# SSD stage of a hybrid decoder layer: projection weights kept as bf16 copies in DRAM, eight V units moved into the run-up, new orders of work

**Profile.** The page is one execution under the profiler, slowest core; times in us unless marked ns, Lnnn a source line. Parts: engine busy times, 40 slices in busy tenths (PEclk is TensorE's granted clock), DMA queues, the critical chain, the costliest instruction groups (busy, mean ns, idle before and its releaser), DMA issues.

```text
span 2744.5 us, 49671 instructions; the slowest of 8 cores (2731.4 to 2744.5 us)
## 1 busy us (share of the span) xinstructions
PE 2474.4 (90%) x14824; PEld 1275.8 (46%) x14824; DVE 1491.7 (54%) x2744; ACT 1525.6 (56%) x2966; POOL 1059.4 (39%) x1458
## 2 busy tenths in 40 slices
PE   2598878899989999999986998979998999999999
PEld 2344433455555544444543444435554554444444
DVE  1488864444433374756636887634444336564754
ACT  4476554787883362544526665568888435442532
POOL 5456655321115533344434554611111454333333
PEclk9799999999999999999997999989999999999999
DMA  8566655762212273544515333140000215443431
GB/s 195 84 98 115 113 95 121 198 127 41 70 59 73 69 217 95 174 146 131 154 47 88 60 56 65 44 139 17 17 9 24 93 55 168 136 144 96 141 116 54
DMA packets 101361, 270.62 MB, mean 99 GB/s; under 512 B 11584, under 2 KB 32192, under 8 KB 99888
## 3 DMA queue, kind: packets, MB, share of 16 engines
q1 hardware_dynamic: 70224, 195.55, 22.8%
q0 software_dynamic: 30880, 71.90, 17.1%
HBM read 309.28 MB, written 47.33 MB: 130 GB/s over the span
## 4 chain that ended last, share of the span: by engine, by line
PE 69%; DVE 9%; issue 7%; ACT 7%; DMA 3%; POOL 3%; POOLq 0%; DVEq 0%; ACTq 0%; SPq 0%
PE ps L114 62%; PE ps L117 4%; PE ps L121 4%; DVE accv L139 2%; DMA xt<-x 1%; DVE MT L127 1%; ACT agv L124 1%; DVE agv L139 1%; DMA wv<-w_v 1%; DMA wx<-w_xbc 1%; POOL actT L127 1%; ACT PT L124 1%; ACT junk L124 1%; POOL R L158 1%; ACT lnv L124 1%
## 5 line engine op out<-in xcount | busy, mean ns | idle before, releaser
L114 PE MATMUL ps<-hT,wup 128*128 128x512 bf16 x2816 | 616.3, 379 | 0.0
L139 DVE SCALAR_TENSOR_TENSOR agv<-ps,pfm_sb,agv 128x511 f32<-128x511 f32 x704 | 481.6, 742 | 53.7 <-ACT agv L124 39.1
L114 PEld LDWEIGHTS ps<-hT,wup 128*128 128x128 bf16 x2816 | 275.5, 98 | 327.8
L124 ACT ACTIVATE agv<-ps,pfm_sb 128x512 f32<-128x512 f32 x352 | 266.1, 777 | 261.2 <-POOL actT L127 166.0
L127 POOL TENSOR_TENSOR actT<-agv 128x512 bf16<-128x512 f32 x176 | 224.1, 1273 | 370.7 <-ACT agv L124 339.0
L124 ACT ACTIVATE PT<-ps 128x512 bf16<-128x512 f32 (+3 forms) x640 | 317.4, 531 | 67.9 <-PE ps L114 54.4
L114 PE MATMUL ps<-wdn,actT 128*128 128x512 bf16 x1408 | 309.3, 379 | 1.4 <-POOL actT L127 1.4
L127 POOL TENSOR_TENSOR x<-x,tb 128x512 f32<-128x512 f32 x128 | 162.5, 1270 | 322.1 <-DVE tb L127 322.1
L114 PE MATMUL ps<-hT,wqk 128*128 128x512 bf16 x1024 | 263.6, 384 | 15.2 <-POOLq L1917 14.1
L127 DVE TENSOR_TENSOR tb<-ps,gate_bc 128x512 f32<-128x512 f32 x128 | 88.4, 691 | 332.6 <-PE ps L114 332.6
L158 POOL TENSOR_SCALAR_AFFINE_SELECT PT<-PT 128x128 bf16<-128x128 bf16 x256 | 73.1, 295 | 499.5 <-ACT PT L124 496.1
(11 more groups left out here) (185 smaller groups left out, 3772.8 us busy)
## 6 DMA issues: line engine op xcount, KB each, us to landing
wup<-scr_wup SPq DMA_DIRECT2D x176, 512.0 KB, 4.3
wx<-w_xbc POOLq DMA_DIRECT2D x96, 256.0 KB, 4.7
x<-x SPq DMA_DIRECT2D x48, 512.0 KB, 4.3
y<-x SPq DMA_DIRECT2D x32, 512.0 KB, 5.5
scr_wup<-w_up POOLq DMA_DIRECT2D x22, 512.0 KB, 7.9
wdn<-scr_wdown SPq DMA_DIRECT2D x22, 512.0 KB, 5.5
scr_v<-vst SPq DMA_DIRECT2D x64, 132.0 KB, 2.9
vtok<-scr_v SPq DMA_DIRECT2D x8, 1056.0 KB, 15.1
```

The lines of the kernel that those rows point to most:

```text
L114: return NO_INST if self.h is None else self.h.matmul(out, lhsT=lhsT, rhs=rhs, start=start, stop=stop)
L124: return NO_INST if self.h is None else self.h.activation(out=out, in_=in_, func=func, **kw)
L139: return NO_INST if self.h is None else self.h.scalar_tensor_tensor(out=out, in0=in0, scalar=scalar, in1=in1, op0=op0, op1=op1)
```

**Old kernel.**

- time, median of 3 (lowest to highest): 2744.94 us (2744.0 to 2745.86)
- the profiled execution's own time: 2746.08 us
- span of its slowest core: 2744.5 us
- PE, DVE, ACT, POOL busy, share of the span: 90%, 54%, 56%, 39%
- SSD stage of the first sequence: about 80 to 435 us of the span
- SSD stage of the second sequence: about 1430 to 1765 us
- one pair in the second sequence, by two `ACT hinb` entries of the chain of waits: 1575.96 to 1612.97 us, 37.0 us
- loads of `wx`, issue to landing, shortest, median, longest: 3.5, 4.7, 33.0 us
- loads of half of `wv`, first sequence, second sequence (median): 15.3 us, 11.7 us
- TensorE clock granted, mean of the slowest core: 0.962 of full speed

**Computes.**

```python
proj = h @ w_in                                     # h: (2048, 1024) per sequence
q, k, v, z, xbc, dt = jnp.split(proj, [o1, o2, o3, o4, o5], axis=-1)
xbc = jax.nn.silu(causal_dwconv(xbc, conv_ssm_w, conv_ssm_b))       # 1536 channels, width 4
xs, bm, cm = jnp.split(xbc, [D_SSM, D_SSM + SSM_GROUPS * SSM_STATE], axis=-1)
y = ssd_chunked(xs * dt[..., None], dt * a, bm, cm)                 # scan over chunks
y = (y + xs * d_skip[:, None]) * jax.nn.silu(z)
y_ssm = rms_norm(y, ssm_norm_g)
y_attn = rms_norm(moba_attention(q, k, v), attn_norm_g)
x = x + gate1 * (jnp.concatenate([y_attn, y_ssm], axis=-1) @ w_out)
# then a ConvFFN: silu(g) * val of a width-3 conv over w_up, and w_down
```

**Patch.**

- On the first sequence SyncE's queue stores the bf16 tiles of the conv, z and V weights into three DRAM scratch tensors once they have landed in SBUF. From the thirteenth conv block on, and for all z and V weights of the second sequence, SyncE's queue loads them from there, with no conversion. Only the first two conv blocks of the second sequence are still issued by GpSimd, from the bf16 copy.
- On the first sequence GpSimd's queue loads a third conv block, the first half of V's weights and all z weights within the norm stage; those of V and z wait until the modulation matmuls have ended.
- Eight of the 32 V units come in the run-up, in banks of ring "M"; the eight pairs have 2, 2, 2, 2, 3, 3, 4, 6 of them, before 3, 3, 3, 3, 4, 4, 6, 6.
- The orders of all engines in run-up and pairs are new. The orders of ScalarE and VectorE are left out below.

```diff
@@ -309,25 +309,28 @@
     return [12 + 6 * p + k for k in range(6)] if p < 6 else [], 2 * p, [e for e in (2 * p + 2, 2 * p + 3) if e < 16]
 
 
-V_PAIR = [3, 3, 3, 3, 4, 4, 6, 6]
+V_START = 8
+V_PAIR = [2, 2, 2, 2, 3, 3, 4, 6]
 V_ALL = [(n % 16, n // 16) for n in range(32)]
 
-PE_START = "dt x0 x1 ct x2 a0 x3 a1 x4 a2 x5 a3 x6 x7 c0 x8 x9 c1 d00 d01 d02 x10 d03 d10 d11 x11 d12 d13"
-PE_PAIR = ("x0 c0 yo00 xt00 xt01 d01 yo01 x1 d00 v0 st00 st01 d02 d03 d11 yd00 yd01 x2 d10 z00 d12 c1 v1 d13 "
-            "xt10 x3 yo11 xt11 z01 v2 yo10 v3 z10 st10 x4 v4 st11 yd10 x5 z11 yd11 v5 ")
...
+PE_START = ("dt x0 x1 ct x2 a0 v0 x3 a1 v1 x4 x5 a2 v2 x6 a3 v3 x7 x8 c0 v4 x9 c1 v5 d00 d01 x10 d03 d02 v6 d10 "
+            "d11 x11 v7 d12 d13 ")
+PE_PAIR = ("yo00 x0 c0 xt00 xt01 d01 yo01 d00 x1 d02 st00 d11 v0 st01 d03 yd00 yd01 x2 d10 c1 d12 z00 v1 d13 "
+            "yo11 xt10 x3 xt11 v2 z01 yo10 z10 st10 v3 x4 v4 st11 yd10 x5 v5 z11 yd11 ")
...
-POOL_START = ("w2 wz w3 e1 f0 f1 w4 e2 f2 f3 w5 e3 wv w6 w7 g0 w8 o w9 w10 w11 w12 w13 g1 D0")
-POOL_PAIR = ("w0 w1 w2 hm0 gap1 cast rsp ytp cast w3 cast hm1 w4 ga00 ga01 D1 rs0 cast cast w5 yt0 cast ga10 corr "
+SP_START = ("x0 x2 x1 x3 x4 v0 v1 x5 x7 x6 r x8 v2 v5 x9 v3 v4 x11 v7 x10 d03 d13 v6 ")
+POOL_START = ("w2 wv f3 w3 f0 w4 w5 e1 f1 e2 w6 f2 w7 w8 wz e3 w9 o w10 w11 g0 D0 g1 ")
+POOL_PAIR = ("hm0 w0 w5 w4 w2 gap1 cast rsp ytp hm1 cast ga00 w3 w1 D1 cast ga01 cast cast rs0 yt0 corr cast ga10 "
             "D2 ")
 
 
...
@@ -339,6 +342,8 @@
     if w in names:
         return names[w]
     k, a = w[0], w[1:]
+    if k == "v":
+        return ("v",) + V_ALL[int(a)]
     if k == "k":
         n, t = a.split(",")
         return ("k", int(n), int(t))
...
@@ -358,7 +363,7 @@
 def pair_units(words, p):
 
     T, c, E = pair(p)
-    v0 = sum(V_PAIR[:p])
+    v0 = V_START + sum(V_PAIR[:p])
     for w in words.split():
         k, a = w.rstrip("p0123456789"), w[len(w.rstrip("p0123456789")):]
         at = c - 1 if a[0:1] == "p" else c + int(a[0]) if a else 0
...
@@ -417,12 +422,22 @@
     yield ("ys", 15, 1)
 
 
+def sp_ssd_order():
+
+    for w in SP_START.split():
+        yield ("rows", 0) if w == "r" else first_unit(w)
+    for p in range(8):
+        yield from pair_units(PE_PAIR, p)
+
+
 def pool_ssd_order():
 
     cast = 0
     for w in POOL_START.split():
         yield first_unit(w)
     for p in range(8):
+        if p == 4:
+            yield ("wv", 1)
         if p == 7:
             yield ("qkv", 0)
         for u in pair_units(POOL_PAIR, p):
...
@@ -432,8 +447,6 @@
                 cast += 1
             else:
                 yield u
-            if p == 5 and u == ("wx", 45):
-                yield ("wv", 1)
     yield from [("ga", 15, 1), ("rs", 15), ("yt", 15)]
 
 
...
@@ -460,6 +473,9 @@
     y_d = dram("y", [NSEQ, S, D], "ExternalOutput")
     scr_a = nc.dram_tensor("scr_acum", [3, 16, S], BF16).ap()
     scr_v = nc.dram_tensor("scr_v", [16, 128, 2, 4, 132], BF16).ap()
+    scr_x = nc.dram_tensor("scr_wx", [12, 128, 8, 128], BF16).ap()
+    scr_z = nc.dram_tensor("scr_wz", [128, 8, 1024], BF16).ap()
+    scr_wv = nc.dram_tensor("scr_wv", [2, 128, 8, 512], BF16).ap()
     scr_g = nc.dram_tensor("scr_gate", [2, NSEQ, 1024], F32).ap()
     scr_w = nc.dram_tensor("scr_wout", [16, 128, 1024], BF16).ap()
     scr_u = nc.dram_tensor("scr_wup", [NJ, 128, 8, 2, 128], BF16).ap()
...
@@ -536,6 +552,7 @@
     xts = r.ring("xt", 8, [128, 1024])
     xn_a = r.ring("xn", 8, [128, 1024])
     wa = r.ring("wa", 2, [128, 8, 1024], BF16)
+    r = Room(YR + 40 * KB)
     big_ones = r.one("big_ones", [128, 1024], BF16)
     junk_a = r.one("junk", [128, 1024], BF16)
 
...
@@ -650,6 +667,8 @@
     squared, rooted, xnormed, xn_used = sig("squared"), sig("rooted"), sig("xnormed"), sig("xn_used")
     zeroed = sig("zeroed")
     d_wq, d_wv = slots("d_wq", 2), slots("d_wv", 1)
+    d_sx, d_sz, d_sv = slots("d_sx", 3), slots("d_sz", 1), slots("d_sv", 1)
+    d_hx, d_hz, d_hv = slots("d_hx", 3), slots("d_hz", 1), slots("d_hv", 1)
     d_vst, d_vt, v_ones = slots("d_vst", 3), slots("d_vt", 4), sig("v_ones")
     q_sq, q_rs = sig("q_sq"), sig("q_rs")
     km_sum, km_done, gate_set, top_set, negm_set = (sig(n) for n in (
...
@@ -716,6 +735,9 @@
         for k in range(8):
             i = e.mm(u.t[:], w(k), hT[:, k, g * 512:(g + 1) * 512], k == 0, k == 7)
         i.then_inc(*u.filled)
+
+    def conv_weight_in(b, n):
+        return (d_wx if (n < 2 if b else n < 12) else d_hx)[n % 3].at(b, n)
 
     def pe_ssd(e, b):
         for s in pe_ssd_order():
...
@@ -745,11 +767,11 @@
                     t = e.mm(u.t[:, i * 128:(i + 1) * 128], da3[c][:, i, :], tri_f[:], True, True)
                 t.then_inc(*u.filled)
             elif kind == "xp":
-                e.wait_ge(*d_wx[c % 3].at(b, c))
+                e.wait_ge(*conv_weight_in(b, c))
                 pe_proj(e, PS.take("X", "xp", b, c), lambda k: wx[c % 3][:, k, :], c // 12)
             elif kind == "z":
                 half = s[2]
-                e.wait_ge(*d_wz[0].at(b))
+                e.wait_ge(*(d_hz if b else d_wz)[0].at(b))
                 u = PS.take("X", "z", b, c, half)
                 e.wait_ge(*u.empty)
                 for k in range(8):
...
@@ -757,8 +779,8 @@
                 i.then_inc(*u.filled)
             elif kind == "v":
                 half = s[2]
-                e.wait_ge(*d_wv[0].at(b, half))
-                u = PS.take("X", "v", b, c, half)
+                e.wait_ge(*(d_hv if b else d_wv)[0].at(b, half))
+                u = PS.take("M" if half * 16 + c < V_START else "X", "v", b, c, half)
                 e.wait_ge(*u.empty)
                 for k in range(8):
                     i = e.mm(u.t[:], hT[:, k, cs], wv[:, k, :], k == 0, k == 7)
...
@@ -1552,8 +1574,14 @@
 
     def pool_first_x(e, b):
         e.dma(wdt[:], wdt_d).then_inc(*d_wdt[0].tick(b))
-        for n in range(2):
-            e.dma(wx[n][:], wx_d[n]).then_inc(*d_wx[n].tick(b, n))
+        for n in range(2 if b else 3):
+            e.dma(wx[n][:], scr_x[n] if b else wx_d[n]).then_inc(*d_wx[n].tick(b, n))
+
+    def pool_first_vz(e, b):
+        e.wait_ge(*PS.of("ada", 1).full)
+        e.wait_ge(*PS.of("ada", 0).full)
+        e.dma(wv[:], wv_d[:, :, 0:512]).then_inc(*d_wv[0].tick(b, 0))
+        e.dma(wz[:], wz_d).then_inc(*d_wz[0].tick(b))
 
     def pool_first_qkv(e, b):
         e.wait_ge(*PS.of("dec", b, 15, 3).full)
...
@@ -1563,10 +1591,10 @@
 
     def pool_ssd(e, b, minus):
         def wx_issue(n):
-            if n < 48:
-                if n >= 3:
-                    e.wait_ge(*PS.of("xp", b, n - 3).full)
-                e.dma(wx[n % 3][:], wx_d[n % 12]).then_inc(*d_wx[n % 3].tick(b, n))
+            if b == 0 and 3 <= n < 12:
+                e.wait_ge(*PS.of("xp", b, n - 3).full)
+                e.wait_ge(*d_sx[n % 3].at(n - 3))
+                e.dma(wx[n % 3][:], wx_d[n]).then_inc(*d_wx[n % 3].tick(b, n))
 
         for s in pool_ssd_order():
             kind, c = s[0], s[1]
...
@@ -1575,15 +1603,17 @@
             elif kind == "qkv":
                 pool_first_qkv(e, b)
             elif kind == "wv":
-                if c:
+                if c and b == 0:
                     e.wait_ge(*PS.of("v", b, 15, 0).full)
-                e.dma(wv[:], wv_d[:, :, c * 512:(c + 1) * 512]).then_inc(*d_wv[0].tick(b, c))
+                    e.wait_ge(*d_sv[0].at(0))
+                if c and b == 0:
+                    e.dma(wv[:], wv_d[:, :, c * 512:(c + 1) * 512]).then_inc(*d_wv[0].tick(b, c))
                 if c == 0:
                     for i in range(3):
                         k = e.memset(vst[i][:], 1.0)
                     k.then_inc(*v_ones.tick(b))
             elif kind == "wz":
-                e.dma(wz[:], wz_d).then_inc(*d_wz[0].tick(b))
+                pass
             elif kind == "cast":
                 if b == 0:
                     if c % 2 == 0:
...
@@ -1592,6 +1622,7 @@
                         e.dma(scr_d[c // 2], wdn_d[c // 2]).then_inc(*d_cd[0].tick(c // 2))
             elif kind == "sel":
                 if c == 1:
+                    e.wait_ge(*dt_v.at("Rm", b, 0))
                     e.wait_ge(*dt_v.at("Rm", b, 1))
                 else:
                     e.wait_ge(*dt_p.at("R%d" % (32 * (c - 1)), b))
...
@@ -1810,29 +1841,59 @@
             e.dma(xts[tt % 8][:], x_d[b, tt * 128:(tt + 1) * 128, :]).then_inc(*d_xt[tt % 8].tick(b, tt))
 
     def sp_ssd(e, b):
-        e.wait_ge(*spa.at("hc", b, 3))
-        e.wait_ge(*spa.at("mc", b, 3))
-        e.wait_ge(*spv.at("l", b, 3))
-        for i in range(3):
-            e.dma(scr_a[i], naT[32 * (i + 1):32 * (i + 1) + 16, :]).then_inc(*d_scr[0].tick(b, i))
-        e.wait_ge(*d_scr[0].at(b, 2))
-
         def rows(c):
             e.dma(R[c % 2][0:3, :].rearrange("p (h l) -> p h l", l=128), scr_a[:, :, c * 128:(c + 1) * 128]).then_inc(
                 *d_R[c % 2].tick(b, c))
 
-        e.wait_ge(*dt_p.at("R96", b))
-        rows(0)
```

(63 more changed lines are left out.)

**Forecast.** The prediction took TensorE to bound the pairs, VectorE close behind. V units 34 us, weight waits 8 and 5, less 3 for the norm stage, made 44 us, so 2701 us, range 2678 to 2726.

**Effect.** The kernel now needs 2.4% less time.

| | before | after |
|---|---|---|
| time, median of 4 | 2745.4 us | 2684.7 us |
| ratio of the times, 95% interval | | 0.9764 (0.9747 to 0.9780) |
| the profiled execution's own time | 2746.08 us | 2686.88 us |
| span of its slowest core | 2744.5 us (core 5) | 2685.3 us (core 7) |

The ratio leaves executions out in which the chip was disturbed, so it says a little more (65 us) than the medians do (61 us). The time lies in the range that was predicted, and the gain is larger than the 44 us of the forecast.

A forecast was written before the change was run, and what follows sets the result against it.

The forecast's parts named there:

- the forecast of the direction: Whole kernel: faster by over 0.2%, chance 0.94; within 0.2% and slower, 0.03 each.
- Once a V unit leaves a pair, VectorE sets the pace at 32.5 us.: SSD pairs: TensorE's work falls from 34.4 to 31.2 us, below VectorE's 32.5; about 2 us back in pairs 0 to 5.
- A V unit is 3.2 us of TensorE; moving eight brings 17 us per sequence.: SSD stages: eight matmuls of 395 ns per unit; eight units move into the run-up's idle time, 34 us in all.
- The waits for weights bring back 13 us, 8 and 5.: SSD stages: shorter TensorE waits for conv and V weights give 8 us in the second sequence, 5 in the first.
- 6 MB more in the norm stage cost 3 us.: Norm stage: 6 MB more read in the first 100 us, on queues already moving 161 GB/s, delay it 3 us.
- the rival, x held back by 37 us: Norm stage: 6 MB delay x's rows 37 us, pairs give back 25, waits nothing: 2757 us; chance of slower 0.03.

**Why the forecast of the direction held and its size was a third short.**

**The main cause.** Two things held the kernel before: GpSimd stood in VectorE's way in the pairs, and weights landed late for TensorE, the more so the shorter the pairs became. The first stood in no term of the forecast. VectorE's multiplications into MT (128 of them, bf16, both inputs in SBUF) took 97.7 us before and 56 after. In a pair of the second sequence that was 3.0 us of standstill, and in one such pair TensorE, starved behind it, lost another 1.7 us at a lower granted clock (0.70 over 5.7 us). Three kernels show that GpSimd is the cause. The pair fell from 37.3 to 33.6 us when SyncE issued the weight loads, stayed at 36.9 us when GpSimd issued the same bf16 loads (gain 15 us in place of 34), and fell to 33.6 us when GpSimd's order in the pairs alone was changed, with all loads still on its queue.

The gain of 61 us (65 by the ratio, 0.9764) comes about half from the weights' new way and half from orders and V units together. With the bf16 copies and SyncE's loads, orders and V units as before, the kernel gained 34 us; with everything but them it gained 34 us as well. Added, they make 68 us, about the 65 us of the whole; both of these kernels have the early loads in the norm stage.

**Why shorter pairs alone brought nothing.** With the new pair orders alone the pair was nearly as short (33.4 us), but the time did not move (ratio 1.0009): in the first sequence TensorE waited 35.5 us for conv weights instead of 12.3. Shorter pairs need earlier weights. With the new orders, V units and early loads but no copies, TensorE waited 27.7 us for conv weights there, and with the copies 10.3 us; the time differs by 30 us. What that kernel without copies has beyond the new pair orders (orders of the run-up, V units, early loads) is worth the other 34 us, and only the V units were tried apart.

**"Once a V unit leaves a pair, VectorE sets the pace at 32.5 us."** This step failed. VectorE's busy time was read as work, but 3.0 us of it per pair was standing still beside GpSimd; the pair went to 32.0 us with VectorE busy 29.3 and TensorE 30.9. VectorE's 32.5 us were no floor, and the mechanism that shortened the pairs most stood in no term of the sum.

**"A V unit is 3.2 us of TensorE; moving eight brings 17 us per sequence."** Mis-sized twice over. The forecast took the mean of 395 ns of a matmul eight times. That mean is its time from start to end, and matmuls overlap. Eight matmuls of a V unit in the kernel before (start us, us):

```profile
1553.53 1.89 PE L114 MATMUL ps<-wv,hT 128*128 128x512 bf16 x8
1555.26 0.38 PE L114 MATMUL ps<-R,naT 128*128 128x512 bf16 x1
```

The next matmul starts 1.73 us after the first of the eight, 216 ns each. The Trainium skill, page "TensorE: Matmul & The Clock Gate", section "Back-to-back issue gap", gives 512/2.4 + 2.5 = 216 ns for a single matmul at full clock and about 131 ns for one in a sustained stream; this trace has 216 ns in the stream, so it agrees with the first figure and not with the second. So eight units are 14 us, not 25. Measured, with the V units put back the kernel lost 24 us of its gain by the times (7 to 40) and 16 us by the stages of core 5, against 34 us in the forecast. Which of the two is nearer is open: in the traces the slowest cores differ.

**"The waits for weights bring back 13 us, 8 and 5."** The waits went about as told in the second sequence (9.2 and 7.5 us before, none after). In the first, V's second half still cost 9.5 us (12.1 before), and conv weights 10.3 us (12.3 before) in other places. But the term counted only the waits of the kernel before, and it is the most mis-sized one. With the old orders the copies and SyncE's loads were worth 34 us, and 19 to 20 us of these are lost when GpSimd issues the bf16 loads, so most of it is what they took off GpSimd. With the new orders they were worth 30 us, with the pair of the second sequence at 32.0 us either way: shorter pairs make the waits for float32 weights longer, and the copies end most of them (27.7 us for conv weights in the first sequence down to 10.3; 5.5 and 8.1 us in the second down to none).

**"6 MB more in the norm stage cost 3 us."** It was 6.6 us (80.2 to 86.8 on core 5). The rows of x are not what it waited for: they held the chain 38.5 us before and 40.3 us after (slowest cores). GpSimd's own queue held it at the barrier; on core 5 the chain of waits has

```profile
76.13 10.30 POOLq L1978
```

So the rival, x held back by 37 us, did not come about, and the cost sat behind the engine that issues the loads. All kernels with the early loads have a norm stage of 85.5 to 87.0 us on core 5, and those without one of 79.2 to 81.1 us. Which of these loads keeps GpSimd's barrier was not tried apart.

**The sum.** 34 + 13 - 3 = 44 us was forecast. The terms were too high for the V units and too low for the weights, the mechanism that shortened the pairs most had no term, and the errors partly offset each other. That the time fell inside the predicted range is in part luck.

**What to carry to other kernels.**

Read an engine's busy time per instruction, not in sum: where one shape has a shortest of 409 ns and a mean of 815, the engine may be blocked, and its busy time is no floor; look at what GpSimd does in those stretches. Then look at what the standstill does to TensorE: here a wait of 2.55 us was followed by a lower granted clock that cost 1.7 us more. Weight loads issued by GpSimd cost VectorE time where they stand ahead of GpSimd's arithmetic and push it into VectorE's instructions with two SBUF inputs; moving the loads to another queue and changing GpSimd's order each took 3.7 us off a pair of 37.3 us here. A shorter pair is worth nothing where the next load sets the pace, so test orders and loads together as well as apart.

**What the runs showed of the hardware.**

One VectorE multiplication of 128x512 bf16 from two SBUF tensors took 409 ns at the least and 3101 ns at the most. With GpSimd's order in the pairs alone changed, 128 of them fell from 97.7 to 67.5 us.

In the profiled execution of the kernel after, cores 6 and 7 ran with a granted clock of 0.81, between TensorE's two levels of 1.2 and 2.4 GHz, for nearly all of the time from about 100 to 260 us of the span, within the first SSD stage, while the other cores of the die did not. Core 7, then core 5, in the same stretch (columns as above):

```profile
197.00:235.90 38.90, 38.12 (x192) 17.91 (x193) 27.23 (x49) 22.77 (x47) 19.00 (x28) 0.79 0.61 107
```

```profile
197.00:235.90 38.90, 37.63 (x227) 18.55 (x225) 31.63 (x57) 25.11 (x53) 21.65 (x30) 0.96 0.54 117
```

At 0.79 core 7 got through 192 matmuls where core 5 did 227, but it was at another point of its pairs. Core 7 was also the slowest core, by 10.3 us over core 5 (2685.3 and 2675.0 us). That the clock cost it this is not shown: core 6, with the same clock, took 2673.8 us, and it waited 1.6 us for conv weights in the first SSD stage where core 7 waited 16.3 us. No core of the kernel before, and none in the traces of the experiments, had such a stretch. What brings it on is open; no run tried it.
